# First modulation and normalization of a two-block transformer by chunk pairs, with four projection tiles open

### What does this kernel compute?

```python
m = silu(cond) @ ada_w + ada_b            # cond: c_ctx (256 context tokens) and c (256 latent tokens)
shift, scale, gate, ... = split(m, 6)     # 1024 features each
h = rms_norm(x, norm1_g) * (1 + scale) + shift
z = h @ ab_w_in                           # 24 tiles of 128 columns and a narrow one
qkv = silu(dwconv(z[qkv part], conv_w))   # tiles 0 to 11 of the kernel's order
...
```

### Which lines change?

The first modulation goes by four pairs of chunks. The shift products have 256 moving columns for each pair and stand between PE's other work; the rows of the scale come through a ring of five, and VectorE does a pair's chunks of h when that pair's rows are done. The conditions are spread over the partitions by PE and VectorE instead of a 1 MB transfer. The squares of x are summed by PE alone, without GpSimd. Tiles 0 to 3 are open at once in four banks (two of them and two weight buffers are new), their evictions follow one another, and the streamed modulation tiles that stood beside tiles 0 to 3 move to later steps.

```diff
-SUMMED = ("n1_0", "n2_0", "n1_1", ...)
+SUMMED = ("n2_0", "n1_1", ...)
+FRONT = 4
+ROW_RING = 5
+COL_RING = 3
...
+        def first_bank(t):
+            return BK[t] if 2 <= t < FRONT else PL[t % 2]
...
+        IN_MODS = {12: (8, 9), 13: (10, 11), 14: (12,), 15: (13, 14), 16: (15,), 17: (16, 17), 18: (18,), 19: (19, 20), 20: (21,), 21: (22,), 22: (23,)}
@@ TensorE
-            for g in range(2):
-                for k in range(KC):
-                    ...
-                    last = mm(MROWS[g][:], CW[:, k, :], A16[:, 4 * g + k // 2, ...], ...)   # 512 columns
-                if g == 0:
-                    norm_sum("n1_0")
-            ...
-            first_tiles("in0", slice(0, T2), T2, h_ready("n1_0"))
-            for s in (2, 3):
-                tile(s, s, slice(0, T2), T2)
+            def front_shift(g, some=range(KC)):
+                for k in some:
+                    if k == 0:
+                        pe.wait_ge(a_cols[g % COL_RING], 16 * (g // COL_RING + 1))
+                        if g >= 2:
+                            pe.wait_ge(mod_front, g - 1)
+                    last = mm(SHIFTS[g % 2][:, 0:256], CW[:, k, :], ACOL[:, g % COL_RING, k // 4, k % 4 * 256:(k % 4 + 1) * 256], ...)
+                    if k == KC - 1:
+                        last.then_inc(shifted, 1)
+            def shift_turns(g):
+                pe.wait_ge(shift_rows, g + 1)
+                ...                                    # two transposes of 128 columns
+            def first_sums(k):
+                pe.wait_ge(n_sq, k + 1)
+                ...                                    # four matmuls of one column
+            def front(j, *chunks):
+                for k in chunks:
+                    ...
+                    pe.wait_ge(n_lo, NORM_S0["n1_0"] + k + 1)
+                    last = mm3(first_bank(j)[:], wh(j)[:, w], wl(j)[:, w], HH[:, k, :], HL[:, k, :], k == 0, k == KC - 1)
+            ...                                        # the spread of the conditions, 16 matmuls
+            for k in range(KC):
+                first_sums(k)
+                if k >= 3:
+                    front_shift(0, ((0,), (1,), (2, 3), (4, 5), (6, 7))[k - 3])
+            shift_turns(0)
+            norm_spread("n1_0")
+            front_shift(1)
+            front(0, 0, 1)
+            front(1, 0, 1)
+            shift_turns(1)
+            front_shift(2)
+            front(0, 2, 3)
+            front(1, 2, 3)
+            shift_turns(2)
+            front_shift(3)
+            front(2, 0, 1, 2, 3)
+            shift_turns(3)
+            front(0, 4, 5)
+            front(1, 4, 5)
+            front(2, 4, 5)
+            front(3, 0, 1, 2, 3, 4, 5)
+            front(0, 6)
+            front(1, 6)
+            for j in range(2):
+                front(j, 7)
+            for j in range(2, FRONT):
+                front(j, 6, 7)
@@ ScalarE
+            copy_shift(0)                              # waits for the pair's shift products
+            ...
+            split(0)
+            split(1)
+            norm_high("n1_0", (0, 1))
+            copy_shift(1)
+            split(2)
+            copy_shift(2)
+            norm_high("n1_0", (2, 3))
+            split(3)
+            copy_shift(3)
+            norm_high("n1_0", (4, 5))
+            norm_high("n1_0", (6, 7))
+            ...                                        # for tiles 0 to 3: split(t + 4) for two, eviction of t, then silu of t - 1
@@ VectorE
+            front_sums(0)                              # two products of one row tile
+            front_sums(1)
+            norm_factor("n1_0")
+            low(0)
+            front_sums(2)
+            front_modulation(0)                        # bias, gain and shift of a pair; waits for its transposes
+            dve.wait_ge(n_bc, 1)
+            front_chunks(0)                            # four products, then four low halves behind ScalarE's high halves
+            low(1)
+            front_sums(3)
+            front_modulation(1)
+            front_chunks(1)
+            front_sums(4)
+            low(2)
+            front_sums(5)
+            front_modulation(2)
+            front_chunks(2)
+            low(3)
+            front_sums(6)
+            front_sums(7)
+            front_modulation(3)
+            front_chunks(3)
+            for t in range(FRONT):
+                if t < 2:
+                    low(t + FRONT)
+                conv(t, t, 0, COL_AT["bconv"], T2)
...
-            with dve.Fori(0, 3) as i:
+            with dve.Fori(0, 2) as i:
                 for s in range(4):
-                    low(s + 2, 4 * i)
-                    conv(s, s, 0, COL_AT["bconv"], T2, i, 4)
+                    low(s + 6, 4 * i)
+                    conv(s + FRONT, s + FRONT, 0, COL_AT["bconv"], T2, i, 4)
                     mod_tile(s, CB0, PROD0, 4 * i)
@@ transfers, in one queue
+ columns table, identity, row 0, x, column pair 0, row 1, weights 0, row 2, column pair 1, weights 1, rows 3 and 4,
+ column pair 2, weights 2, rows 5 and 6, column pair 3, weights 3, row 7, streamed modulation tiles 0 and 1
```

More of the change, by code:

```diff
@@ L84 @@
 MODULATED = {"n1_0": (0, 0), "n2_0": (0, 3), "n1_1": (1, 0), "n2_1": (1, 3)}
-SUMMED = ("n1_0", "n2_0", "n1_1", "n2_1", "mix", "final1", "cross", "mlp", "final2")
+SUMMED = ("n2_0", "n1_1", "n2_1", "mix", "final1", "cross", "mlp", "final2")
 EARLY = KC - 2
@@ L191, in moving, with column_pairs @@
         return b.reshape(-1, P, BLOCK)
+    def column_pairs(w):
+        k, m = w.shape
+        return w.reshape(2, 4, P, m // 256, 256).transpose(3, 0, 2, 1, 4).reshape(-1, P, BLOCK)
     def rows_of(w):
@@ L237, in lay_out @@
         "mem_in": tr(a["mem_2"][0]),
-        "a_head": moving(a["ada_w"][0][:, :A_COLS * P]),
+        "a_head": column_pairs(a["ada_w"][0][:, :A_COLS * P]),
         "a_stream": np.concatenate([rows_of(a["ada_w"][0][:, A_COLS * P:]), rows_of(a["ada_w"][1])]),
@@ L367, in two_blocks_kernel @@
         QKV = place("qkv", [P, 12, T2])
+        uv_at = cursor[0]
         UV = place("uv", [P, 8, T2])
@@ L383, in two_blocks_kernel @@
         PROD0 = place("mod_products0", [P, D])
+        AROW = place("a_rows", [P, ROW_RING, BLOCK])
+        cursor[0] = uv_at
+        ACOL = place("a_cols", [P, COL_RING, 2, BLOCK])
+        cursor[0] = zone + FRONT * T2 * 4
+        WHF = place("w_high_front", [P, 2, BLOCK], F32R)
+        WLF = place("w_low_front", [P, 2, BLOCK], F32R)
+        assert cursor[0] <= uv_at
+        cursor[0] = zone
+        CW = place("cond_wide", [P, KC, P])
+        MR = place("mod_rows", [2, 4, 256])
+        assert cursor[0] <= zone + FRONT * T2 * 4
         cursor[0] = inverse_at
@@ L473, in wh @@
         def wh(n):
+            if 2 <= n < FRONT:
+                return WHF[:, n - 2, :]
             return WH[:, slot(n), :] if slot(n) < 2 else WH2[:, slot(n) - 2, :]
         def wl(n):
+            if 2 <= n < FRONT:
+                return WLF[:, n - 2, :]
             return WL[:, slot(n), :] if slot(n) < 2 else WL2[:, slot(n) - 2, :]
@@ L482, in two_blocks_kernel @@
         BK = [BKS[:, i, :] for i in range(6)]
-        MROWS = [BK[1], BK[5]]
+        SHIFTS = (BK[1], BK[5])
+        def first_bank(t):
+            return BK[t] if 2 <= t < FRONT else PL[t % 2]
         ROWS = [(BK[0], BK[1]), (PL[0], PL[1])]
@@ L509, in two_blocks_kernel @@
         dn_scaled = sem("dn_scaled")
-        a_first = [sem(f"a_first{i}") for i in range(4)]
-        a_rows = [sem(f"a_rows{i}") for i in range(4)]
+        a_cols = [sem(f"a_cols{i}") for i in range(COL_RING)]
+        a_rows = [sem(f"a_rows{i}") for i in range(ROW_RING)]
+        cond_spread, shifted, shift_rows, shift_turned, mod_front = map(
+            sem, ("cond_spread", "shifted", "shift_rows", "shift_turned", "mod_front"))
         m_front = sem("m_front")
@@ L514, in two_blocks_kernel @@
         a_landed = [sem(f"a_landed{i}") for i in range(2)]
[L516 to L519, removed]
+        w_high, w_low, pe_done, tile_out = map(sem, ("w_high_ready", "w_low_ready", "pe_done", "tile_out"))
+        cond_ready, mod_ready, init, m_acc = map(sem, ("cond_ready", "mod_ready", "init", "m_acc"))
+        rows_in = sem("rows_in")
         n_sq, n_early, n_ss, n_root, n_std, n_bc, n_xn, n_hi, n_lo = map(sem, ("n_sq", "n_early", "n_ss", "n_root", "n_std", "n_bc", "n_xn", "n_hi", "n_lo"))
@@ L670, in free_bank @@
             def free_bank(t, off=0):
-                pe.wait_ge(tile_out, t + 1 + off)
+                pe.wait_ge(tile_out, (t - 1 if FRONT <= t < FRONT + 2 else t + 1) + off)
             def tile(n, t, x, width, off=0):
@@ L727, in norm @@
                 norm_spread(name)
-            pe.wait_ge(init, 1)
-            pe.wait_ge(cond_ready, 1)
-            for g in range(2):
-                for k in range(KC):
[L735 to L740, removed]
-                if g == 0:
-                    norm_sum("n1_0")
@@ L743, in _ @@
[L743 to L747, removed]
```

(169 more changed lines are left out.)

14 lines of the change are left out of this document (2 added, 12 removed).

### Where does the old version spend its time?

The page is one execution under the profiler, slowest core; times in us unless marked ns, Lnnn a source line. Parts: engine busy times, 40 slices in busy tenths (PEclk is TensorE's granted clock), DMA queues, the critical chain, the costliest instruction groups (busy, mean ns, idle before and its releaser), DMA issues.

```text
span 1631.7 us, 31148 instructions
## 1 busy us (share of the span) xinstructions
PE 1535.8 (94%) x11566; PEld 1355.6 (83%) x11566; DVE 1126.5 (69%) x1853; ACT 797.4 (49%) x1437; POOL 122.9 (8%) x139
## 2 busy tenths in 40 slices
PE   5899988899899999999899999999999889999998
PEld 3688878787688888878786799999898669999997
DVE  5986866544798888887735478875666755577653
ACT  2545554243544545322445567765445455666542
POOL 2000052512000000010000010001000001000000
PEclk8999999899899999999899999999899999999999
DMA  9354520002244445566431045556454214255552
GB/s 368 108 180 164 186 66 2 3 2 78 94 177 170 165 166 179 174 213 217 173 110 52 5 151 190 183 197 214 144 168 143 84 59 143 92 191 182 186 188 90
DMA packets 62957, 230.80 MB, mean 141 GB/s; under 512 B 6800, under 2 KB 8080, under 8 KB 62352
## 3 DMA queue, kind: packets, MB, share of 16 engines
q1 hardware_dynamic: 61408, 223.37, 39.5%
q0 software_dynamic: 1168, 5.80, 1.0%
q10 hardware_dynamic: 288, 0.33, 0.1%
HBM read 228.43 MB, written 1.05 MB: 141 GB/s over the span
## 4 chain that ended last, share of the span: by engine, by line
PE 85%; DVE 8%; ACT 4%; issue 2%; DMA 1%; POOL 1%; DVEq 0%; ACTq 0%; POOLq 0%
PE proj L662 23%; PE proj L663 23%; PE proj L664 23%; PE bank L714 1%; PE bank L925 1%; DVE w_low L2165 1%; ACT w_high L1647 1%; PE proj L1145 1%; DMA ident_sb<-ident 1%; PE bank L942 1%; PE bank L972 1%; POOL tmp L1516 1%; PE proj L1147 1%; PE proj L1146 1%; PE bank L1160 1%
## 5 line engine op out<-in xcount | busy, mean ns | idle before, releaser
L662 PE MATMUL proj<-h_high,w_high 128*128 128x256 f32 (+1 forms) x1776 | 583.0, 328 | 19.9 <-DVE h_low L2198 13.5
L663 PE MATMUL proj<-h_low,w_high 128*128 128x256 f32 (+1 forms) x1776 | 572.0, 322 | 0.0
L664 PE MATMUL proj<-h_high,w_low 128*128 128x256 f32 (+1 forms) x1776 | 570.6, 321 | 0.0
L2165 DVE TENSOR_TENSOR w_low<-w_raw,w_high 128x1024 fp32r<-128x1024 f32 x322 | 393.3, 1224 | 152.9 <-ACT w_high L1647 151.5
L1647 ACT ACTIVATE w_high<-w_raw 128x1024 fp32r<-128x1024 f32 x322 | 337.9, 1054 | 232.0 <-PE proj L664 228.0
L662 PEld LDWEIGHTS proj<-h_high,w_high 128*128 128x128 f32 x1776 | 337.2, 190 | 56.5 <-issue 18.4
L664 PEld LDWEIGHTS proj<-h_high,w_low 128*128 128x128 f32 x1776 | 337.8, 190 | 27.2
L663 PEld LDWEIGHTS proj<-h_low,w_high 128*128 128x128 f32 x1776 | 337.5, 190 | 24.4
L662 PE MATMUL proj<-act_high,w_high 128*128 128x256 f32 (+1 forms) x608 | 190.6, 313 | 0.1
L663 PE MATMUL proj<-act_low,w_high 128*128 128x256 f32 (+1 forms) x608 | 189.7, 312 | 0.0
L664 PE MATMUL proj<-act_high,w_low 128*128 128x256 f32 (+1 forms) x608 | 189.3, 311 | 0.0
(11 more groups left out here) (413 smaller groups left out, 1911.2 us busy)
## 6 DMA issues: line engine op xcount, KB each, us to landing
w_raw<-w_stream SPq DMA_DIRECT2D x322, 512.0 KB, 3.3
a_ring<-a_stream SPq DMA_DIRECT2D x80, 512.0 KB, 4.1
a_first<-a_head SPq DMA_DIRECT2D x4, 1024.0 KB, 18.0
a_first<-a_stream SPq DMA_DIRECT2D x4, 1024.0 KB, 18.6
x<-x_in SPq DMA_DIRECT2D x1, 2048.0 KB, 10.3
late_tab<-late_tables POOLq DMA_DIRECT2D x1, 1408.0 KB, 6.6
cond_rows<-cond_rows SPq DMA_DIRECT2D x1, 1024.0 KB, 5.6
cond_rows<-cond_rows POOLq DMA_DIRECT2D x1, 1024.0 KB, 5.1
```

What stands on the lines that cost most here:

```text
L662: mm(out_, wh, xh, start=first, stop=False)
L663: mm(out_, wh, xl, start=False, stop=False)
L664: return mm(out_, wl, xh, start=False, stop=last)
L2165: v.tensor_tensor(wl(n), RAW[:, n % 4, :], wh(n), ALU.subtract).then_inc(w_low, 1)
```

### How fast was the old version?

| | |
|---|---|
| median time | 1633.59 us |
| the profiled execution's own time | 1633.56 us |
| its span | 1631.7 us |
| PE / DVE / ACT / POOL busy | 94% / 69% / 49% / 8% |
| chain that ended last | PE 85%, DVE 8%, ACT 4%, issue 2% |
| mean granted TensorE clock | 0.973 |

### What was expected?

TensorE was taken to bound the kernel until the last projection tile, with a chain through DVE in front; the fourth tile ending near 66 instead of 72.1 us saves 6 us, giving 1627.5 us, range 1622 to 1633.5.

### Did it help?

The edit hardly moved the run time (+0.39%).

The changed kernel takes 1639.32 us (median of 6 runs, 1635.49 to 1642.11), the kernel before 1632.74 us beside it: a ratio of 1.0039, 95% interval 1.0029 to 1.0050. It is slower by 0.4% where 0.4% faster was forecast (1627.5 against 1633.6 us). Run again in a later session it took 1640.52 us against 1631.58, a ratio of 1.0057 (1.0042 to 1.0071). The profiled execution of the changed kernel is its fastest, 1635.49 us.

What follows compares the result with a forecast made beforehand.

Steps and rivals of the forecast that it cites:

- its end at 20 us: Front: the sum of squares was estimated done at 20 us, after x at 10 us.
- the first projection matmul near 30: Front: the first projection matmul was estimated near 30 us, 17 us earlier than its 47.55 us before.
- the 72.1 of the prediction: Kernel before: fifth tile's weight half started at 70.93 us and took 1.23, so four tiles are behind at 72.1 us.
- the 6 us that were forecast: End of the front: the fourth tile was to end near 66 us instead of 72.1, 6 us earlier.
- the 10 us of VectorE's work: Later steps: four deferred modulation tiles cost DVE 4 x 2.4 = 10 us, mostly in its idle time.
- 30 us of VectorE's work from 27 us on: Front on DVE: five rows (12.2 us), three weight halves (3.7), four chunk pairs (14); last chunk at 57 us without waits.
- 4 us of waits: Front on DVE: waits move the last chunk from 57 us to near 61; their cost was put at 3 to 7 us.
- only 24 matmuls after the last chunk: End of the front: 24 matmuls remain after the last chunk; some 23 took 5.0 us before, so fourth tile near 66.
- The waits behind ScalarE's copies: Front: shift-sum copies ahead of the high halves, their PE products behind projection matmuls; may cost DVE 3 to 7 us.
- The other side as it was named: Pair waits last 8 us more than allowed, deferred tiles stall PE 3 us: about 1639 us; slower given 0.09.
- The 8 us: Front, each pair: waits between PE, ACT and DVE last 8 us more than allowed, part of the case for 1639 us.
- 27 was counted: Front: DVE's remaining near 30 us of work was counted from about 27 us on.

### Why was the prediction wrong?

The prediction was 6 us faster, from a front (all work up to the fourth projection tile) that ends at 66 instead of 72 us; measured was 6.6 us slower, and 8.9 us in a second session. Two causes are shown, each by undoing it alone: with the sum of squares back on GpSimd the kernel took 1634.2 us, with the deferred modulation tiles cut short 1634.8 us, against 1640.5 us for the whole change and 1631.6 to 1631.9 us for the kernel before. Both undone together was not run.

- **The sum of squares on TensorE, on the path.** The prediction put its end at 20 us and the first projection matmul near 30; this is the step that failed most. It took GpSimd's additions for a cost and left TensorE's replacement without a price of its own: 64 passes of one column in place of 24, between the first pair's shift products. The eight passes of a chunk took 1.71 us at a granted clock of 0.50, the sums ended at 27.9 us, the root that every chunk of h waits for came at 28.7 us (31.6 in a second trace) and the first projection matmul at 38.1. With six of the eight squares added up on GpSimd again, and the first pair's shift products ahead of the sums, the last 24 passes took 2.84 us at clock 1.00, the root came at 25.5, and the fifth tile began at 68.3 us instead of 73.8 and 76.6. In the kernel before it began at 73.0 us (the 72.1 of the prediction is when its weights were ready), so 4.7 of the 6 us that were forecast were within reach, and this part of the change spent them. How much of the loss is the number of passes and how much the clock was not tried apart. An estimate: at the pace of those 24 passes, 64 take 7.6 us; they took 11.1 (4.29 for the first 32 and four times 1.71), so some 3.5 us of that are the clock. That the kernel with the sums back still wasn't faster than the kernel before is the deferral's doing: it took back 7.0 us in that trace.
- **The deferred modulation tiles.** The prediction said that the 10 us of VectorE's work moved from the first four tiles to later steps would fall mostly into VectorE's idle time. The time was idle, but VectorE works in order: in two steps, at 157 and 171 us, a 0.32 us copy and a 0.18 us product that TensorE waits for now stood behind two modulation tiles, and TensorE waited 1.2 and 1.8 us. With this deferral alone the kernel before took 1634.9 us against 1631.6, with a loss of 3.50 us in the trace between 156 and 175 us, so the change acts there too and not only in the first 75 us; with four of the deferred tiles cut to 16 of 1024 columns in the changed kernel the loss there was zero, and it took 1634.8 us in place of 1640.5. The two halves, 3.4 us by the deferral alone and 3.2 us left without it, were both measured in the second session, where the whole was 8.9 us; the 2.4 us between stay open. That they add up to the 6.6 us of the first session proves nothing.
- **VectorE as the engine that sets the front.** The prediction counted 30 us of VectorE's work from 27 us on and 4 us of waits, and only 24 matmuls after the last chunk. The lengths were right: 33.7 us from the first pair's products to the last low half of h, where 34 were forecast, and 5.6 us of matmuls after a wait of 0.5. But TensorE was bound at the same time, by shift products and projection matmuls with no gap over 0.6 us from 47.7 us on. Taking three rows out of VectorE's chain gained 1.5 us between the root and the fifth tile; cutting the shift products of three pairs as well gained another 7.6 us there. The waits behind ScalarE's copies were foreseen: 2.4 and 1.2 us before the low halves of the second and third pair.
- **The other side as it was named.** The prediction's strongest case against itself was 8 us more of waits in the pairs and a stall of 3 us from the deferred tiles, 1639 us in all. The stall was 3.5 us. The 8 us stood not in the pairs but ahead of them: the first pair's products began at 35.3 us where 27 was counted. That its 1639 us met the measured 1639.3 is in part luck.
- **The bookkeeping of one trace.** The kernel before lost 2.3 us or more against all seven other traces between 175 and 433 us. The trace of a single execution, the fastest of six, thus showed the changed kernel only 1.8 us behind at its end; the stretches in which the change acts had to be read by themselves.

### What carries over to other kernels?

When work is moved off one engine, price it on the engine that takes it, at the clock that this engine has there: 40 more one-column passes looked like nothing and held up everything behind the root. Idle time of an in-order engine is free only for work that stands behind the short operations another engine waits for; look up what follows in its order, not its busy share. And if two engines are bound in the same stretch, lightening one shows little: here VectorE gave 1.5 us alone, and 7.6 more came only with TensorE's share.

### What did the runs show of the hardware?

- The clock column can't be taken at its word at the start of a run. Two windows of TensorE in the first trace of the changed kernel (us, busy and instructions, granted clock, DMA share, GB/s), both in the spread of the conditions, 32 equal passes of 128 columns:

```profile
5.00:6.00 1.00, 1.00 (x7) 1.00 1.10 438
8.00:9.00 1.00, 1.00 (x11) 1.00 0.97 410
```

  Both print 1.00, but 7 passes started in one microsecond and 11 in the other: they came 0.21 us apart up to 7.6 us and 0.11 us apart from 7.8 us on. In the kernel before the passes of the first 512-column products came 0.86 us apart up to 19.5 us and 0.43 us apart from 20 us on, under a printed 1.00 as well. By their pace TensorE ran at the 1.2 GHz level at first, in both kernels.
- TensorE's granted clock fell to 0.50 while the one-column passes of the sums ran (at 14 to 15 us in one trace of the changed kernel, at 13 to 14 in the other), after some 2 us of idle time, and came back only in the second pair's 16 shift passes, at 35 and 37 us. In between PE's busy column read 5.00 of 5.00 in the windows of 15 to 25 us. A full busy column in the profile is therefore no sign of the 2.4 GHz level. With the sums on GpSimd the clock fell too, at 15 to 16 us, in the first shift products after 4.8 us of idle time, and was back at 1.00 by 19 us. So the runs don't show that one-column passes make the clock fall; they show 20 us at 1.2 GHz where these passes stood between shift products, and under 4 us where shift products stood alone.
- The root of the changed kernel came 2.9 us later in the second trace than in the first, by the same program: 0.9 us because the sums began later, and 2.0 us because the first 32 passes took 6.29 us instead of 4.29, with the clock falling earlier in them.
- A VectorE product of two SBUF operands took up to 2.28 us beside GpSimd's additions and 1.22 us without them, in the run with the sums on GpSimd as in the kernel before (2.27 us); an addition took 1.26 us at the shortest and 2.14 at the longest in that run. The Trainium skill says as much (SBUF — State Buffer, section "SBUF: two separate sides"): a port pair is shared by the two engines, held for a whole instruction, and the other one blocks; the trace agrees. Here it mattered little, since VectorE was idle behind its second row.
